# A hybrid recurrent decoder step: VectorE scales all eight input tiles, the squares are summed in two wide steps, the S5 step widths move, and 22 warming products replace 7

### What does this kernel compute?

```python
def rmsnorm(x, w):
    y = x * rsqrt(mean(x * x, axis=-1) + EPS)
    return y * w

def mixer_layer(x, ...):
    h = rmsnorm(x, norm_w)
    proj = h @ w_in                      # 25 chunks of 128 columns
    # S5 branch: step = exp(log_step); mag = exp(lam_re * step)
    #            ab = mag * (cos, sin)(lam_im * step); scan of s = ab * s + bb @ u
    # HGRN2 branch: gates with lower bounds lb = cumsum(softmax(logits))
    ...
    out = mix @ w_out
    return x + out
```

### Which lines change?

VectorE scales all eight tiles of the first layer (ScalarE did four), and does so ahead of the S5 step widths, which now come behind the lower bounds. The squares are summed by two additions of two tiles each in place of six additions of one; four products with the ones matrix finish the sum instead of two. The S5 magnitudes are computed behind the qk products. The start has 22 products of the ones matrix instead of 7. The small w_up loads are issued one chunk later.

```diff
-WARM = 7
+WARM = 22
...
-            if layer == 0 and k >= KH:
-                eng.wait_ge(xw_act, k - KH + 1)
-            else:
-                eng.wait_ge(xw_ready, (KH if layer else 0) + (layer - 1 if layer else 0) * KT + k + 1)
+            eng.wait_ge(xw_ready, layer * KT + k + 1)
...
-                    if layer == 0 and i == 1:
+                    if layer == 0 and i == 2:
                         sp.wait_ge(wup_zero, 1)
                         for q in range(4):
                             sp.dma_start(wup[32 * q:32 * q + 16, :, :], w_up).then_inc(wup_in, 16)
...
+            def first_mean_square():
+
+                for n in range(2):
+                    pe.wait_ge(sum_ready, n + 1)
+                    for k in (KH * n, KH * n + 1):
+                        mm = nc.tensor.matmul(wk[:, 0, 0:TT], ones_d[:, :], h[:, k, :], start=(k == 0), stop=(k == KH + 1))
+                mm.then_inc(ms_done, 1)
...
                     if k == SUM_AT[layer]:
-                        mean_square(layer)
+                        if layer:
+                            mean_square(layer)
+                        else:
+                            first_mean_square()
...
-                if n == 0:
-                    act.wait_ge(par_in, 16)
-                    for k in range(KH, KT):
-                        step(fn(xw[:, k, :], x[:, k, :], ACT.Copy, scale=par(Q_NORM + k)), xw_act)
...
-            def s5_phases():
-
-                lr, li = par(Q_LR, LS), par(Q_LI, LS)
-                step(tt(sw[:, 1, :], lr, sw[:, 0, :], ALU.mult))
-                step(tt(sw[:, 2, :], li, sw[:, 0, :], ALU.mult))
+            def s5_magnitudes():
+
+                step(tt(sw[:, 1, :], par(Q_LR, LS), sw[:, 0, :], ALU.mult))
                 settle()
                 step(tt(mag[:, :, :], sw[:, 1, :].unsqueeze(2).to_broadcast([P, LS, NPW]),
                         c("mult")[:, 0:NPW].unsqueeze(1).to_broadcast([P, LS, NPW]), ALU.mult))
                 settle()
                 flat = mag[:, :, :].rearrange("p s m -> p (s m)")
                 accurate_exp(flat, flat, [z[:, :, :].rearrange("p s m -> p (s m)") for z in (are, aim, mtmp)])
+
+            def s5_phases():
+
+                step(tt(sw[:, 2, :], par(Q_LI, LS), sw[:, 0, :], ALU.mult))
...
+            def first_sum_squares():
+                for k in (0, KH):
+                    dve.wait_ge(sq_ready, k + KH)
+                    step(tt(h[:, k:k + 2, :], h[:, k:k + 2, :], h[:, k + 2:k + 4, :], ALU.add), sum_ready)
+
...
             dve.wait_ge(par_in, 16)
-            s5_steps()
-            for k in range(KH):
+            for k in range(KT):
                 scale_by_weight(0, k)
-            for m in range(1, KT - 1):
-                sum_squares(0, m)
+            first_sum_squares()
...
                 if layer == 0:
                     lower_bounds()
+                    s5_steps()
                     s5_phases()
...
                 if layer == 0:
+                    s5_magnitudes()
                     dve.wait_ge(small_in, 32)
```

More of the change, by code:

```diff
@@ L276, in build @@
         sum_ready, diag_used = sem("sum_ready"), sem("diag_used")
-        xw_ready, xw_act, first_evac = (sem(n) for n in ("xw_ready", "xw_act", "first_evac"))
+        xw_ready, first_evac = (sem(n) for n in ("xw_ready", "first_evac"))
         half_done = sem("half_done")
@@ L575, in mean_square @@
             def mean_square(n):
-                pe.wait_ge(sum_ready, n + 1)
+                pe.wait_ge(sum_ready, n + 2)
                 nc.tensor.matmul(wk[:, 0, 0:TT], ones_d[:, :], h[:, 0, :], start=True, stop=False)
@@ L1094, in _ @@
                 if layer == 0:
+                    act.wait_ge(par_in, 16)
                     act.wait_ge(cst_in[0], 16)
@@ L1167, in scale_by_weight @@
             def scale_by_weight(layer, k):
-                if layer == 0 and k == 0:
-                    dve.wait_ge(x_in[0], 16)
+                if layer == 0 and k % KH == 0:
+                    dve.wait_ge(x_in[k // KH], 16)
                 step(ts(xw[:, k, :], x[:, k, :], par(Q_NORM + layer * KT + k), None, ALU.mult), xw_ready)
@@ L1226, in s5_phases @@
                 accurate_exp(flat, flat, [z[:, :, :].rearrange("p s m -> p (s m)") for z in (are, aim, mtmp)])
+            def s5_phases():
+                step(tt(sw[:, 2, :], par(Q_LI, LS), sw[:, 0, :], ALU.mult))
+                settle()
                 step(ts(sw[:, 2, :], sw[:, 2, :], 1.0 / (2 * np.pi), None, ALU.mult))
```

### What did one profiled run look like?

The page is one execution under the profiler, slowest core; times in us unless marked ns, Lnnn a source line. Parts: engine busy times, 40 slices in busy tenths (PEclk is TensorE's granted clock), DMA queues, the critical chain, the costliest instruction groups (busy, mean ns, idle before and its releaser), DMA issues.

```text
span 335.5 us, 7013 instructions
## 1 busy us (share of the span) xinstructions
PE 318.3 (95%) x2854; PEld 270.9 (81%) x2854; DVE 218.7 (65%) x493; ACT 100.8 (30%) x206; POOL 43.1 (13%) x81
## 2 busy tenths in 40 slices
PE   4999998999999999899999999999999999989991
PEld 3788887878888897788988888878888889878990
DVE  3489499956625984858659546674643588586644
ACT  5242200150430011495215500124222010169421
POOL 3004850006000000233000000000500000022000
PEclk9699999999999999999999999999999999999998
DMA  7988722232543522789936573232346162498803
GB/s 274 289 279 298 278 91 98 69 122 74 154 120 87 182 76 65 262 109 268 400 122 185 164 244 96 93 96 91 108 128 180 23 187 69 102 276 153 251 3 129
DMA packets 43601, 52.83 MB, mean 157 GB/s; under 512 B 21040, under 2 KB 22640, under 8 KB 43568
## 3 DMA queue, kind: packets, MB, share of 16 engines
q1 hardware_dynamic: 40400, 45.71, 43.6%
q0 software_dynamic: 1728, 6.29, 8.4%
q10 hardware_dynamic: 1440, 0.37, 0.5%
HBM read 47.31 MB, written 4.72 MB: 155 GB/s over the span
## 4 chain that ended last, share of the span: by engine, by line
PE 83%; DVE 6%; ACT 4%; DMA 4%; issue 1%; POOL 0%; DVEq 0%; POOLq 0%
PE pr L571 47%; PE pr L880 9%; PE pr L592 3%; DMA w_lo<-in_w_out 3%; PE wk L701 2%; PE pr L860 2%; PE wk L672 2%; PE wk L778 2%; DVE att L1445 1%; PE wk L716 1%; PE wk L705 1%; DMA parm<-in_par 1%; PE wk L654 1%; PE wk L770 1%; PE wk L629 1%; PE wk L641 1%
## 5 line engine op out<-in xcount | busy, mean ns | idle before, releaser
L571 PE MATMUL pr<-h,wring 128*128 128x264 f32 x736 | 171.6, 389 | 0.0
L571 PEld LDWEIGHTS pr<-h,wring 128*128 128x128 f32 x736 | 137.2, 190 | 25.0 <-issue 1.5
L880 PE MATMUL pr<-a_hi,w_hi 128*128 128x264 f32 x96 | 27.7, 289 | 0.6 <-DMA w_lo<-in_w_out 0.6
L880 PE MATMUL pr<-a_hi,w_lo 128*128 128x264 f32 x96 | 27.2, 283 | 0.0
L880 PE MATMUL pr<-a_lo,w_hi 128*128 128x264 f32 x96 | 27.2, 283 | 0.0
L1070 ACT ACTIVATE zs<-pr 128x264 f32<-128x264 f32 x16 | 6.2, 390 | 68.6 <-PE pr L571 65.7
L999 ACT ACTIVATE v<-pr 128x264 f32<-128x264 f32 x12 | 4.7, 388 | 47.3 <-PE pr L571 47.3
L880 PEld LDWEIGHTS pr<-a_hi,w_hi 128*128 128x128 f32 x96 | 18.1, 188 | 0.9 <-DVE x L1603 0.8
L1445 DVE COPY_PREDICATED att<-masks,wk 128x512 f32<-128x512 int32 x20 | 17.7, 954 | 1.0
L880 PEld LDWEIGHTS pr<-a_lo,w_hi 128*128 128x128 f32 x96 | 18.1, 188 | 0.1
L880 PEld LDWEIGHTS pr<-a_hi,w_lo 128*128 128x128 f32 x96 | 18.0, 188 | 0.0
(11 more groups left out here) (283 smaller groups left out, 504.4 us busy)
## 6 DMA issues: line engine op xcount, KB each, us to landing
wring<-in_w_in SPq DMA_DIRECT2D x100, 256.0 KB, 3.2
wring<-in_w_out SPq DMA_DIRECT2D x20, 256.0 KB, 4.3
w_hi<-in_w_out POOLq DMA_DIRECT2D x6, 512.0 KB, 6.1
w_lo<-in_w_out POOLq DMA_DIRECT2D x6, 512.0 KB, 6.8
x<-in_xt SPq DMA_DIRECT2D x2, 528.0 KB, 4.7
out_y<-h SPq DMA_DIRECT2D x4, 264.0 KB, 2.1
ss<-in_hg_in SPq DMA_DIRECT2D x2, 512.0 KB, 4.0
qm<-sample_values SPq DMA_DIRECT2D x8, 128.0 KB, 3.2
```

The source lines that it names most:

```text
L571: mm = nc.tensor.matmul(ring_bank(layer, i)[:, 0:TT], wring[:, slot, n, :], h[:, k, :], start=(k == 0), stop=(k == KT - 1))
L880: mm = nc.tensor.matmul(ring_bank(layer, i)[:, 0:TT], w[:, j % WSLOTS, n, :], a[:, k, :], start=(first and n == 0 and p == 0), stop=(not f ...
```

### How fast was the old version?

| | before |
|---|---|
| median of 3 runs | 336.71 us (336.07 to 336.92) |
| profiled execution, its own time | 337.35 us |
| span of the profiled execution | 335.5 us |
| TensorE matmul busy | 318.3 us (95%) |
| VectorE busy | 218.7 us (65%) |
| ScalarE busy | 100.8 us (30%) |
| chain that ended last: TensorE | 83% |
| mean granted clock of TensorE | 0.985 |

### Faster or slower?

The edit hardly moved the run time (+0.49%).

| | before | after |
|---|---|---|
| median | 336.11 us (335.42 to 337.07, 13 runs) | 337.52 us (337.05 to 339.21, 13 runs) |
| ratio of the times | | 1.0049 (95% interval 1.0037 to 1.0062) |
| profiled execution, its own time | 337.35 us | 337.52 us |
| its span | 335.5 us | 335.7 us |
| TensorE matmul busy | 318.3 us | 321.8 us |

The kernel became slower by 1.4 us. The profiled execution of before took longer than any of its 13 timed runs (337.35 us beside 335.42 to 337.07 us), so the two spans are nearly equal; the traces show how the time moves, the medians what it comes to.

What follows compares the result with a forecast made beforehand. TensorE's order was taken to bound the first 17.3 us: warming to 8.3 us, passes of 5.8 us and low-rank work of 1.0 us put L571 at 15.2 us, 2.1 us won; predicted 334.7 us, 333.9 to 336.2 us.

Steps and rivals of the forecast that it cites:

- 2.1 us: Gain forecast in the head: first row of L571 at 15.2 us for 17.34 us, expected to last to the end.
- The head: First 17.3 us, where TensorE's order was said to set the end: project_first, mean square and low-rank products behind one another.
- the faster pace of its later products: In the warming: TensorE speeds up near 4.5 us, about 29 passes left at an estimated 0.13 us, end near 8.3 us.
- low-clock pace: In the warming of before: fourteen passes at 0.239 us for 128 columns, taken as the low-clock pace of 264-column passes.
- the magnitudes, about 4.1 us, mostly fill a wait of 3.49 us: On VectorE at their new place: magnitudes of about 4.1 us mostly fill its 3.49 us wait for TensorE.
- Step widths there are shorter than the magnitudes that leave, so the gain should last.: On VectorE after the head: step widths arriving are shorter than the magnitudes leaving, so the gain should last to the end.
- a warming pace that never rises: Head rival: warming stays at 0.239 us, 44 passes end at 11.6 us, time 337.8 us; slower by over 0.3%: chance 0.06.

### Why was the prediction wrong?

The change was forecast to win 2.1 us in the head of the program and to keep it: 334.7 us, within 333.9 to 336.2 us. Measured were 337.52 us beside 336.11 us, ratio 1.0049 (1.0037 to 1.0062).

**The main cause.** The change put the S5 magnitudes into a stretch in which VectorE waited for TensorE, just ahead of its operands for the first levels, and there they ran beside GpSimd's sines and took 5.9 us where the stretch held 3.5 us. (A level is a group of small products of TensorE between two chunks; VectorE makes its operands.) From the operands of level 1 on VectorE has no idle time until level 3, and level 3 begins about 15 us after their start: 41.21 to 56.20 us before, 39.09 to 54.22 us with both pieces of S5 work put back, 38.46 to 53.27 us with GpSimd's sines cut short. So what delays that start delays the end. In the changed kernel it is at 41.09 us, only 0.12 us earlier than before, although TensorE is 2.58 us earlier in the head. TensorE waits 1.74 us at level 2 and its clock falls to half speed behind that wait.

With both pieces of S5 work, step widths and magnitudes, back in their old places and all else as changed, the kernel took 335.41 us beside 336.72 us (ratio 0.9969); with one of them back it did not get faster than before: 338.75 us beside 336.68 us with the magnitudes back (ratio 1.0059), 336.71 us beside 336.72 us with the step widths back (ratio 1.0026). With both moved, but GpSimd's sine series cut to one term (a kernel that leaves out part of the sines), it took 334.32 us beside 336.68 us (ratio 0.9934). So the moves cost mainly by what they ran into, and not by their own length.

**The head: right in kind, near in size.** Forecast: warming ends at 8.3 us at the faster pace of its later products, the clock stays up, the third chunk starts at 15.2 us in place of 17.34 us. Measured: 8.3 us, clock 1.00, 14.76 us. (The forecast's low-clock pace is meant per column: 0.239 us for 128 columns of warming, 0.468 us for 264.) The Trainium skill, "TensorE: Matmul & The Clock Gate", section "Part 1: The HAM clock gate (the "warmup" mystery)", has the array throttled by default and released by activity. The traces agree: 44 passes in 7.41 us where fourteen took 3.35 us, and twelve passes behind them in 2.84 us at full speed, in 5.62 us at half.

**The base: one long execution.** The 2.1 us were worked out from one execution that took 337.35 us, more than any of the 13 timed runs of before (335.42 to 337.07 us). With 22 warming products alone the old kernel gained 1.77 us in the head of its trace, but 1.0 us in the median (335.70 beside 336.68 us). The median that the forecast started from, 336.71 us of three runs, was 336.11 us over 13 runs. Neither made the forecast wrong: with GpSimd's sines out of the way the kernel gained 2.4 us in the median.

**The step that failed: "the magnitudes, about 4.1 us, mostly fill a wait of 3.49 us".** The step had the magnitudes overrun the wait by 0.6 us. They took 5.9 us, because GpSimd ran its sines beside them, and overran it by some 2.5 us: VectorE was through with the qk products at 35.1 us, 2.6 us earlier than before, TensorE's level 0 had moved forward by as much (36.76 us, not 39.35 us), so the stretch between was still about 3.5 us long, an estimate from these rows, and would have ended near 38.6 us. In the kernel before, the magnitudes had ended at 26.4 us and the sines began at 29.4 us. With the sines cut to one term the same work took 4.2 us. With the step widths alone put back the sines ended at 38.0 us, while the magnitudes ran: these took 4.9 us, and six of their operations right behind the sines' end took 1.62 us in place of 2.61 us. The Trainium skill, "SBUF — State Buffer", section "Who interferes with whom", says that a VectorE instruction with two inputs in SBUF contends with a GpSimd instruction that reads SBUF, and that issue order decides which of the two is blocked. The trace agrees: the two-input operations of the exponential took 386 ns in the median and up to 591 ns beside GpSimd, 242 ns without it. Some operations with one input were slowed as well, 0.41 us for 0.20 us.

**"Step widths there are shorter than the magnitudes that leave, so the gain should last."** True of VectorE's stage ahead of the gates (its operands for the sines were ready at 25.4 us in place of 29.1 us), but it asked for one path only. The forecast looked at one wait of VectorE and not at what follows: from their start to the end of level 3's operands VectorE needs 14.9 us before and 14.7 us after, without a pause. With that start at 41.09 us, level 3 can't begin ahead of 55.8 us, 0.4 us earlier than before, whatever the head gains. The path through GpSimd was overlooked as well: with the magnitudes back and the step widths left behind the head, VectorE waited 1.78 us for the sines.

**What was not foreseen: the clock behind the wait.** The forecast's way to a slower kernel was a warming pace that never rises; it didn't happen. In the changed kernel's trace the chunk behind level 2 took 4.66 us for 3.83 us. With the magnitudes back, where the wait was 1.98 us, it took 5.96 us, and the runs split: 336.47 to 336.89 us with a mean clock of 0.995 or above, 338.14 to 340.20 us at 0.991 or below. None of the 13 runs of the changed kernel is above 0.991. In its trace TensorE began level 3 0.6 us later than VectorE's operands would have allowed, so there the waits took back all but 0.4 us of the head's gain and the lower clock the rest and 0.2 us more. How the 1.4 us between the medians divide was not measured apart, and that the wait is what brings the fall is argued from its place: with 7 warming products the changed kernel waited 1.73 us and its clock did not fall in the trace.

### What carries over to other kernels?

Before work is moved into an idle stretch of an engine, look at what begins and what ends that stretch and how far the same change moves each of the two; then follow the engine on to its next idle time, since a stretch without any is a second bound right behind the first. Cost the moved work with the neighbours that it will run beside, not as it ran alone. And take the base from the median of many runs, not from the one execution that was profiled: the runs of the kernel before lay up to 1.65 us apart, more than the loss that was measured.

### What did the runs show of the hardware?

- A wait of TensorE of 1.74 us was followed by some 3 us at the half clock, one of 1.98 us by some 7 us; a wait of 1.73 us in the changed kernel with 7 warming products, and two of 1.01 and 1.04 us with the step widths back, were not followed by a fall in the profiled executions. With the step widths back three of ten runs still had the lower mean clock and took about 2 us more.
- The recorded clock was 1.00 from 8 to 12 us in the changed kernel with 7 warming products, while its twelve passes took 5.64 us, the pace of the half clock (5.62 us before, recorded at 0.50). The warming of the changed kernel is like it: 15 passes from 1.04 to 4.40 us and 11 in the one us from 6 to 7 us, both recorded at 1.00. In the head the durations of passes tell the clock, the record doesn't. Nor does the mean clock alone tell the quicker run: of the ten runs of the changed kernel with 7 warming products four with 0.995 or 0.996 took 338.57 to 338.83 us, six with 0.988 to 0.991 took 337.07 to 338.18 us.
- VectorE operations of 128x80 float32 with two inputs in SBUF took 242 ns alone and up to 591 ns beside GpSimd's operations on 128x160; some with one input took 410 ns for 200 ns.
